# A head's sums of squares inside a half product, and ScalarE's root ahead of that half product's copy

### What does this kernel compute?

```python
o = o_f + rev(o_b)
o = o * lax.rsqrt(jnp.mean(o * o, axis=-1, keepdims=True) + EPS)
o = o * p['hg_norm_w'][l].astype(F32).reshape(HG_HEADS, HG_DV)
o_hg = o.reshape(B, L, HG_WIDTH) * jax.nn.silu(g.astype(F32))
```

### Which lines change?

A constant, NORM_AFTER = 3, is added. Where the step of half product n is NORM (n = 14, 26, 38, 50), TensorE makes it inside the half product, behind step k = 3 (that is behind 12 of the 24 matmuls), and no longer behind the half product and the half of a quad. ScalarE makes its part of NORM, the wait for the sums and the root, ahead of its wait for half product n and that half product's copy, and no longer behind them. VectorE's list is as it was, and so are all other steps, the loads and their order.

```diff
--- before.py
+++ after.py
@@ -80,6 +80,7 @@
 HEAD_TILES = 3
 HEAD_STEPS = 2 * HEAD_TILES - FIRST_STEP
 DIAG, LEVEL0, KTURN, KV, OUT, NORM = 0, 1, 8, 9, 10, 11
+NORM_AFTER = 3
 
 
 def tile_column(tile):
@@ -1085,6 +1086,9 @@
                     split_hi(unit)
                 if n in ADA_TURN:
                     ada_row(ADA_TURN[n])
+                inside = step_at(n) and step_at(n)[1] == NORM
+                if inside:
+                    step(*step_at(n))
                 eng.wait_ge(sem("half_made"), n + 1)
                 if kind == "q":
                     if i:
@@ -1108,7 +1112,7 @@
                     else:
                         eng.wait_ge(sem("hy_conv"), at - 1)
                     spread(src, padm[:, at % 2, :], half, "half_free")
-                if step_at(n):
+                if step_at(n) and not inside:
                     step(*step_at(n))
             take_u(4)
 
@@ -2296,7 +2300,7 @@
                     last = mm(ps[:, 5, 0:TP], ones[:, :], o_hg[:, h, TS:T], start=True, stop=True)
                 last.then_inc(sem("head_steps"), 1)
 
-            def half_product(n, unit, half):
+            def half_product(n, unit, half, between=None):
 
                 bank = half_bank(n)
                 hi, lo = unit_ready(unit)
@@ -2308,6 +2312,8 @@
                         eng.wait_ge(sem("h_split"), k + 1)
                     last = split_product(ps[:, bank, 0:HT], [x[:, k * P:(k + 1) * P] for x in (hi, lo)],
                                          (h_hi[:, k, cols], h_lo[:, k, cols]), k == 0, k == KD - 1)
+                    if between and k == NORM_AFTER:
+                        step(*between)
                 last.then_inc(sem("half_made"), 1)
 
             def turn_u(i):
@@ -2369,7 +2375,9 @@
                     eng.wait_ge(sem("v_ready"), V_BANKS.index(half_bank(n)) + 1)
                 elif n >= 3:
                     eng.wait_ge(sem("half_free"), n - 2)
-                half_product(n, tile_unit(n // 2), n % 2)
+
+                inside = step_at(n) if step_at(n) and step_at(n)[1] == NORM else None
+                half_product(n, tile_unit(n // 2), n % 2, inside)
                 if n == 2 * HEAD_TILES:
                     eng.wait_ge(sem("v_ready"), V_BANKS.index(3) + 1)
                 if n == 2 * HEAD_TILES + 1:
```

### What did one profiled run look like?

How to read it: one execution, slowest core, us unless ns; L and a number is a source line. 1 busy time by engine, 2 the same in 40 slices (tenths; PEclk the granted TensorE clock), 3 DMA queues, 4 the chain that set the end, 5 groups by cost and what they waited for, 6 DMA issues and landing times.

```text
span 900.4 us, 15408 instructions
## 1 busy us (share of the span) xinstructions
PE 877.2 (97%) x6024; PEld 775.5 (86%) x6024; DVE 714.7 (79%) x903; ACT 446.7 (50%) x718; POOL 38.9 (4%) x58
## 2 busy tenths in 40 slices
PE   8999999899999899999999999999999999999997
PEld 3469898798898798688889999999999999998885
DVE  5744865966966985699788999999999999988635
ACT  5835434334343323334566756565655656565443
POOL 2200000100000000002000000000000000000000
PEclk9999999999999999999999999999999999999999
DMA  8756244244134344324700243324323332346703
GB/s 279 268 188 207 64 148 141 40 156 146 63 127 147 96 163 139 90 71 68 237 16 32 77 147 109 103 82 132 100 82 127 109 109 76 132 170 205 248 0 118
DMA packets 39280, 112.85 MB, mean 125 GB/s; under 512 B 4471, under 2 KB 12663, under 8 KB 38568
## 3 DMA queue, kind: packets, MB, share of 16 engines
q1 hardware_dynamic: 33944, 93.58, 31.6%
q0 software_dynamic: 4800, 17.99, 6.6%
q10 hardware_dynamic: 464, 0.30, 0.1%
HBM read 101.48 MB, written 10.37 MB: 124 GB/s over the span
## 4 chain that ended last, share of the span: by engine, by line
PE 84%; DVE 8%; DMA 3%; ACT 3%; issue 2%; SPq 0%; ACTq 0%; DVEq 0%
PE ps L2042 19%; PE ps L2044 19%; PE ps L2043 19%; PE ps L2549 14%; PE ps L2062 2%; PE ps L2123 2%; PE ps L2404 2%; PE ps L2267 1%; DMA xin<-in_x_sample 1%; PE ps L2449 1%; DMA raw<-in_slots 1%; DVE o_hg L1643 1%; PE ps L2279 1%; DVE KK L1603 1%; DVE w_lo L1411 1%
## 5 line engine op out<-in xcount | busy, mean ns | idle before, releaser
L2042 PE MATMUL ps<-h_hi,w_hi 128*128 128x320 f32 x588 | 187.8, 319 | 0.7 <-issue 0.7
L2044 PE MATMUL ps<-h_hi,w_lo 128*128 128x320 f32 x588 | 183.1, 311 | 0.0
L2043 PE MATMUL ps<-h_lo,w_hi 128*128 128x320 f32 x588 | 183.0, 311 | 0.0
L2042 PEld LDWEIGHTS ps<-h_hi,w_hi 128*128 128x128 f32 x588 | 111.8, 190 | 2.5 <-issue 1.4
L2043 PEld LDWEIGHTS ps<-h_lo,w_hi 128*128 128x128 f32 x588 | 111.7, 190 | 0.0
L2044 PEld LDWEIGHTS ps<-h_hi,w_lo 128*128 128x128 f32 x588 | 111.6, 190 | 0.0
L1905 DVE TENSOR_TENSOR w_lo<-raw,w_hi 128x1024 fp32r<-128x1024 f32 (+1 forms) x53 | 64.2, 1213 | 18.6 <-ACT w_hi L1253 17.6
L1253 ACT ACTIVATE w_hi<-raw 128x1024 fp32r<-128x1024 f32 (+1 forms) x53 | 55.5, 1048 | 33.0 <-PE ps L2044 32.9
L1411 DVE TENSOR_TENSOR w_lo<-raw,w_hi 128x1024 fp32r<-128x1024 f32 x42 | 51.1, 1225 | 6.4 <-ACT w_hi L917 5.2
L2042 PE MATMUL ps<-w_hi,h_hi 128*128 128x512 f32 x120 | 49.2, 410 | 0.2 <-issue 0.2
L1905 DVE TENSOR_TENSOR w_lo<-wsum,w_hi 128x1024 fp32r<-128x1024 f32 x38 | 46.4, 1222 | 1.0 <-ACT w_hi L1253 0.4
(11 more groups left out here) (341 smaller groups left out, 2084.0 us busy)
## 6 DMA issues: line engine op xcount, KB each, us to landing
raw<-in_slots SPq DMA_DIRECT2D x138, 512.0 KB, 4.9
acts<-actf POOLq DMA_DIRECT2D x22, 320.0 KB, 2.5
raw<-in_slots SPq DMA_DIRECT2D x24, 256.0 KB, 5.8
xf<-acts SPq DMA_DIRECT2D x12, 320.0 KB, 6.8
wsum<-acts SPq DMA_DIRECT2D x10, 320.0 KB, 7.6
xin<-in_x_sample SPq DMA_DIRECT2D x4, 512.0 KB, 11.4
grow<-gates POOLq DMA_DIRECT2D x2, 1024.0 KB, 11.6
x<-in_x_sample POOLq DMA_DIRECT2D x2, 1024.0 KB, 10.5
```

The source lines that it names most:

```text
L2042: mm(out, lhs[0], rhs[0], start=first, stop=False)
L2043: mm(out, lhs[0], rhs[1], start=False, stop=False)
L2044: return mm(out, lhs[1], rhs[0], start=False, stop=last)
```

### How long did it take before?

| | |
|---|---|
| median of 3 runs | 902.2 us (901.83 to 902.96) |
| the profiled execution | 902.2 us, span 900.4 us, mean granted clock 0.994 |
| TensorE matmul busy | 877.2 us (97%) |
| VectorE busy | 714.7 us (79%) |
| ScalarE busy | 446.7 us (50%) |
| share of the chain that ended last | PE 84%, DVE 8%, DMA 3%, ACT 3%, issue 2% |

### What was expected?

VectorE's chain behind ScalarE's root was taken to stall TensorE ahead of level 1, with DIAG bounding the gain. Heads 0 to 3 give 1.6 + 1.3 + 1.6 - 0.1 = 4.4 us: 902.2 - 4.4 = 897.8 us, range 895.0 to 900.6.

### What happened to the run time?

Faster: a run takes 0.5% less time than it did.

The changed kernel takes 897.54 us (896.59 to 899.03, 4 runs) beside 902.02 us (901.46 to 902.96, 4 runs) of the kernel before: a ratio of 0.995, with a 95% interval of 0.9937 to 0.9963. That is 4.5 us less, 3.3 to 5.7 by the interval. The profiled execution took 897.85 us, with a span of 896.0 us and a mean granted clock of 0.999.

A forecast was written before the change was run, and what follows sets the result against it.

The forecast's parts named there:

- The sums: TensorE, half product 14 in head 0: sums start at 148.76 and end at 150.2 us, not 152.99.
- The break: TensorE leaving and re-entering a half product: 0.1 us later in each of four heads, bounds -0.1 and 0.24.
- The added wait: TensorE's wait for the squares inside the half product: priced at nothing, squares done 0.8 us ahead of the sums.
- The root: ScalarE, head 0: table load doesn't wait for the sums; root starts at 150.2, not 153.03, 2.83 us earlier.
- VectorE's gain: VectorE's chain behind the root keeps 1.6 of 2.83 us in head 0, its wait moving from root to DIAG.
- Level 1: TensorE's stall ahead of level 1 falls from 1.82 to 0.1 to 0.4 us, without a lowered clock.
- The turn: TensorE's turn of the row behind split, load and row copy: 1.6, 1.3 and 1.6 us earlier in heads 0 to 2.
- rival 1: First loads land in 3.5 us in heads 0 and 2 too: gain 6.6, about 895.6 us; chance 0.17.
- The sum: Whole kernel: heads 0 to 3 give 1.6 + 1.3 + 1.6 - 0.1 = 4.4 us, for 897.8 us.
- the late square: Rival 4: sums wait w in the half product in four heads, gain 4.4 - 4w, loss from w = 1.1 us; chance 0.05.
- the clock lowers elsewhere: Rival 2: clock falls behind stalls at the turn, costing 1.7 us each; 899.0 to 900.6 us; chance 0.13.

The follow-up runs named there:

- e4: The changed kernel with the sums three steps earlier in the half product, behind step k = 0: 899.61 us, ratio 0.9977 to the kernel before.
- e1: The changed kernel with ScalarE's list put back, so only TensorE's sums are early: 903.6 us, ratio 1.002 to the kernel before.
- e3: The changed kernel with the sums two steps later, behind step k = 5: 896.53 us, ratio 0.9945 to the kernel before.
- e8: e6 with DIAG of heads 1 to 3 also made inside its half product, behind k = 3: 891.05 us, ratio 0.9878 to the kernel before.
- e6: The changed kernel with ScalarE copying the modulation's row ahead of its split of a weight unit: 893.72 us, ratio 0.9908 to the kernel before.
- e7: The kernel before with ScalarE copying the modulation's row ahead of its split of a weight unit: 899.07 us, ratio 0.9969 to the kernel before.

### Why was the prediction right?

897.8 us was forecast and 897.54 measured; the span of the profiled execution is the one forecast, 896.0 us. By its steps:

- **The sums.** Forecast 1.8 us behind the half product's start; measured 148.38 - 146.54 = 1.84. The break was taken at 0.1 us; DIAG starts 9.82 us behind that start in both kernels (156.78 - 146.96 and 156.36 - 146.54), so it costs nothing that these rows show. Head 3, which has only this cost, is as long as before. The 0.1 us of the forecast doesn't show.
- **The added wait** is covered by the half product's first half, as forecast; e4 takes the cover away, and TensorE then waits 0.51 us in each head.
- **The root.** Forecast 2.83 us earlier; measured from the half product's start, 153.03 - 146.96 = 6.07 became 149.78 - 146.54 = 3.24: 2.83. The table load didn't wait for the sums; that it mustn't be late either is e1. The Trainium skill ("ScalarE: Activation LUTs", section "What ACT_TABLE_LOAD costs") has about 2.66 us for a change of tables with its drain. Here the root starts 149.78 - 148.49 = 1.29 us after its load does, so no further drain stands between the two; nor does one stand ahead of the load, which starts as the split ends (147.43 + 1.05 = 148.48). For this load the measurement decides against the Trainium skill's figure.
- **VectorE's gain.** Forecast 1.6 a head, with a new wait of 1.2 for DIAG; measured 12.87 - 11.21 = 1.66 (scores against the half product's start), with a wait of 1.21. e3 and e8 show DIAG to be the bound, from both sides.
- **Level 1.** Forecast 0.1 to 0.4 us of stall; measured 0.17, 0.39 and 0.19, without a lowered clock in any. The prediction said that what the clock gives back in heads 1 and 2 is lost again in a wait for the row. It is lost again, but in two places: the turn's wait grew by 0.32 and 0.77 us, and the wait of 0.96 ahead of level 3, which the prediction didn't have, is VectorE's pace once more.
- **The turn.** Here the sizes were off. Forecast 1.6, 1.3 and 1.6 us; the heads gave 1.16, 1.49 and 1.25. VectorE's gain did reach SyncE: the first load behind VectorE's split is issued 1.64, 1.61 and 1.59 us earlier against the head's square. But it took longer to land than the 4.68 us that I carried over. SyncE issued it in head 0 at

```profile
176.16 2.70 SPq L741 DMA_DIRECT2D raw<-in_slots  x5
```

and the split that waits for it started at 181.31, 5.15 us later. In heads 1 and 2 it is 3.74 (240.78 to 244.52) and 5.01 us (303.79 to 308.80), beside 3.55 and 4.65 before. So 0.47, 0.19 and 0.36 us were lost to the landing, which is what the heads lack of these 1.6 us, to within 0.1. That the turn hangs on this load is shown by e6. Over the ten profiled executions the first load landed in 4.6 to 5.1 us in head 0, 4.6 to 5.0 in head 2 and 3.5 to 3.8 in head 1, in every kernel: a short or a long landing belongs to the head, so rival 1's short landings in heads 0 and 2 never came, and head 1's own figure was the one to carry over. Why it differs by head, and why it was longest in the changed kernel's execution in heads 0 and 2, stays open; no run varied these loads.
- **The sum.** The heads gave 3.90 us of the 4.4; the rest of the agreement, 0.42 us, is the start of this one execution. So the mechanism is borne out, but that the forecast lies within 0.3 us of the median is in part luck; the gain is known to between 3.3 and 5.7 us.

Of the rivals, the late square (e4) has about the price worked out for it, 4 x 0.51 = 2.0 us beside 1.9 by the heads and 2.4 by the medians, and doesn't come at k = 3. That the clock lowers elsewhere didn't happen: the stalls of up to 1.72 us ahead of the turns were not followed by it.

### What carries over to other kernels?

When a wait is taken off an engine's chain, look for the next event that the chain meets and that doesn't move with it: the gain is the distance to that event (here DIAG, 1.6 of 2.83 us), and moving that event too is the next step. A result that is wanted early has to be early in the lists of both engines that make it; one half of such a change can cost time by itself. A small copy that another engine waits for doesn't belong behind an instruction that waits for a load.

### What was not expected of the hardware?

A stall of one size was followed by a lowered clock or not. In the kernel before, 1.82 us was not, and 2.00 and 1.79 were; in e7 1.78 and 1.98 were not, and 1.79 was; in e1 2.35 was in head 0 and was not in head 2 (level 1 to level 2 takes 6.61 us there and 5.07 here), with a granted clock of 0.66 and 1.00 over 5 us. What decides it is open. And matmuls of another product put between the twelfth and thirteenth matmul of an accumulation cost no more than the same matmuls behind it: 9.82 us from the half product to DIAG either way.
